# The 64-row passes of a mixture-of-experts stage, run last instead of between the 232- and 200-row passes

### What does this kernel compute?

```python
logits = (h @ w_router + b_router)
top_val, top_idx = lax.top_k(logits, 4)          # 4 of 32 experts for each token
gates = jax.nn.softmax(top_val, axis=-1)
...
act = clamped_swiglu(xb @ w_gu[e] + b_gu[e])     # xb: the rows of expert e, 1024 -> 2 x 1024
y = act @ w_dn[e] + b_dn[e]                      # 1024 -> 1024
...
x = x + sum over the 4 experts of gate * y
gate = jax.nn.sigmoid(rmsnorm(x, norm_ple_g[i]) @ w_ple_gate[i])
x = x + gate * (p[i] @ w_ple_proj[i])
return rmsnorm(x, norm_final_g)
```

### What was edited?

One place in one tuple: the class 64 moves from behind 232 to the end.

```diff
-WIDTHS = (96, 108, 112, 120, 128, 232, 64, 200, 192, 168, 144, 136)
+WIDTHS = (96, 108, 112, 120, 128, 232, 200, 192, 168, 144, 136, 64)
```

### Where does the old version spend its time?

The page is one execution under the profiler, slowest core; times in us unless marked ns, Lnnn a source line. Parts: engine busy times, 40 slices in busy tenths (PEclk is TensorE's granted clock), DMA queues, the critical chain, the costliest instruction groups (busy, mean ns, idle before and its releaser), DMA issues.

```text
span 2143.2 us, 56799 instructions
## 1 busy us (share of the span) xinstructions
PE 2101.0 (98%) x23506; PEld 1747.5 (82%) x23506; DVE 1000.6 (47%) x2164; ACT 369.4 (17%) x768; POOL 600.5 (28%) x905
## 2 busy tenths in 40 slices
PE   9999999999799999999999999999999999999998
PEld 7545566544488999999999999899999999999443
DVE  4665467534644545454444442442223433343574
ACT  3120166501411101010000000010000000000444
POOL 0466678300123131313122120132112222222420
PEclk9999999999999999999999999999999999999999
DMA  5100011512399999999999985797667888885741
GB/s 213 46 19 13 6 61 39 194 53 75 108 410 416 418 416 420 412 375 366 351 348 348 338 332 206 287 412 269 231 228 262 299 313 303 306 315 199 256 157 40
DMA packets 101821, 528.25 MB, mean 246 GB/s; under 512 B 22328, under 2 KB 26216, under 8 KB 49616
## 3 DMA queue, kind: packets, MB, share of 16 engines
q1 hardware_dynamic: 76896, 465.58, 57.4%
q0 software_dynamic: 24816, 61.12, 8.3%
HBM read 496.06 MB, written 27.30 MB: 244 GB/s over the span
## 4 chain that ended last, share of the span: by engine, by line
PE 91%; DVE 3%; issue 2%; ACT 2%; DMA 1%; POOL 1%; POOLq 0%; DVEq 0%; SPq 0%; ACTq 0%
PE ps L1999 23%; PE ps L1996 20%; PE ps L2014 19%; PE ps L1703 5%; PE ps L2074 3%; PE ps L2027 3%; PE ps L1808 3%; PE ps L1692 3%; PE ps L1815 2%; PE ps L1722 1%; PE ps L1654 1%; PE ps L1788 1%; PE ps L1756 1%; PE ps L1687 1%; DVE x L1537 1%
## 5 line engine op out<-in xcount | busy, mean ns | idle before, releaser
L1999 PE MATMUL ps<-xT,wg 128*64 128x108 f32 (+5 forms) x10752 | 504.0, 256 | 9.4 <-issue 6.2
L1999 PEld LDWEIGHTS ps<-xT,wg 128*64 128x64 f32 x10752 | 500.4, 138 | 13.1 <-issue 13.1
L1996 PE MATMUL ps<-xT,wg 128*128 128x144 f32 (+5 forms) x3072 | 429.7, 303 | 0.0
L1996 PEld LDWEIGHTS ps<-xT,wg 128*128 128x128 f32 x3072 | 426.6, 190 | 2.0 <-issue 0.6
L2014 PE MATMUL ps<-actT,wd 128*64 128x108 f32 (+9 forms) x5376 | 410.7, 274 | 0.4 <-issue 0.4
L2014 PEld LDWEIGHTS ps<-actT,wd 128*64 128x64 f32 (+1 forms) x5376 | 406.5, 152 | 1.4 <-issue 0.6
L1504 DVE TENSOR_SCALAR gb<-ps,bcur 128x256 f32<-128x256 f32 x264 | 127.8, 484 | 470.8 <-PE ps L1996 245.7
L925 ACT ACTIVATE sg<-gb 128x256 f32<-128x256 f32 x264 | 110.1, 417 | 1209.8 <-DVE gb L1504 1209.8
L642 POOL DMA_INDIRECT xg<-normalised_rows,rowc x184 | 178.3, 969 | 74.0 <-issue 45.7
L672 POOL COPY rowc<-rowq 128x8 uint32 (+1 forms) x34 | 6.4, 189 | 581.8 <-DVE xT L1478 579.4
L1517 DVE STREAM_TRANSPOSE yb<-ps 128x1024 f32<-128x1024 f32 x27 | 33.7, 1250 | 290.6 <-PE ps L2014 290.6
(11 more groups left out here) (428 smaller groups left out, 1986.9 us busy)
## 6 DMA issues: line engine op xcount, KB each, us to landing
wg<-in_w_gu SPq DMA_DIRECT2D x264, 1024.0 KB, 7.4
wd<-in_w_dn SPq DMA_DIRECT2D x132, 1024.0 KB, 7.7
expert_rows<-yb POOLq DMA_DIRECT2D x60, 128.0 KB, 5.9
expert_rows<-yb POOLq DMA_DIRECT2D x28, 160.0 KB, 5.3
hT<-in_x_cm SPq DMA_DIRECT2D x8, 512.0 KB, 7.3
cumb<-gate_sums SPq DMA_DIRECT2D x4, 1024.0 KB, 4.7
x<-in_x_tm SPq DMA_DIRECT2D x1, 4096.0 KB, 12.4
wout<-in_w_out SPq DMA_DIRECT2D x1, 4096.0 KB, 21.0
```

The lines of the kernel that those rows point to most:

```text
L1996: ins = m.matmul(ps[:, f % 2, g_ * W:g_ * W + w], wg[:, f, k, g_, :], xT[:, k, 0:w], start=(k == 0), stop=(k == KT - 1))
L1999: ins = m.matmul(ps[c:c + 64, f % 2, g_ * W:g_ * W + w], wg[:, f, k, g_, c:c + 64], xT[:, k, 0:w], start=(k == 0), stop=(k == KT - 1))
```

### How long did it take before?

| | us |
|---|---|
| median of 3 runs | 2144.84 |
| lowest and highest run | 2142.67, 2151.13 |
| the profiled execution's own time | 2144.75 |
| span of its trace | 2143.2 |
| PE busy | 2101.0 (98%) |
| DVE, POOL, ACT busy | 1000.6, 600.5, 369.4 |

### What was expected?

PE was taken as the bound, busy 2101.0 of 2143.2 us, so a later first block shifts the end. 2144.75 + 6.7 (stores) + 1.6 (clock) = 2153.05, say 2153.0 us; range 2146.0 to 2158.5, 8 times in 10.

### Did it help?

The edit cost 0.58% of the run time.

The changed kernel took 2159.59 us (median of nine runs, 2154.41 to 2161.28), the kernel before 2145.29 us (median of nine, 2142.67 to 2151.13). The ratio is 1.0058, 95% interval 1.0045 to 1.0071: slower by 0.58%, or 12.4 us on 2145.29 (9.7 to 15.2). The profiled execution of the changed kernel has an own time of 2155.39 us and a span of 2153.8 us, against 2144.75 and 2143.2 us before: 10.6 us more. These two traces are compared here.

What follows compares the result with a forecast made beforehand.

Steps and rivals of the forecast that it cites:

- PE's products: In all passes: nothing added or removed, the same 33 passes with the same widths; 0 us.
- the code waits: First 64-row pass, now behind 136 rows: still runs new code, waits stay; 0 us, bounds -7.38 and +2.05.
- the middle: Where 200 rows now follow 232: weights are asked for half a pass ahead, nothing won or lost; 0 us.
- The stores: After the last down product: the stores land later because that product is shorter; +6.7 us, bounds +2.9 and +7.8.
- the bulk keeps its time: SP's 7 MB at the last pass's end: last stores land 24.42 us after its issue, so 7.79 us later after the product.
- the smaller store: Last pass's store: 4 x 64 KB instead of 4 x 160 KB, 0.39 MB less, saves 1.1 us.
- The clock: Ahead of the first block's turn: PE idles some 8 us and its granted clock falls; +1.6 us, bounds 0 and +7.1.
- Code waits that go with the place: First 64-row pass: its 7.38 us came from its surroundings and vanish behind 136 rows; 2145.6 us, chance 0.10.
- POOL's order only: Last stores: held by POOL's order, not the bulk; +2.9 instead of +6.7, 2149.2 us or 2147.6 without clock; chance 0.15.
- The clock down through the whole first gate product: L2065 and first 16 records of L2074: clock stays down, 7.1 us instead of 1.6; 2158.6 us, chance 0.13.
- Ready sooner: Last stores: nothing holds them, they follow the results, ACT's copy saves 1.0 us; 2143.7 us, chance 0.05.
- What would show it: Changed kernel's trace: stores landing 16 to 17 us after last down product, L2058 some 8 us before L2065, clock below 1.00.

Runs made afterwards that it cites:

- b_twoloops: Kernel before with PE's loop of the 64-row class written twice, so its second pass runs code of its own: 2154.26 against 2147.35 us, ratio 1.0037.
- a_mid: Changed kernel with the 64-row class between those of 144 and 136, late but not last: 2146.91 against 2147.35 us for the kernel before, ratio 1.0000.
- three further traces: The changed kernel run again three times, unedited, each with another trace: 2158.54, 2155.43 and 2160.43 us.
- The early bulk: SP's bulk issued part by part during the last gate and up: changed kernel ratio 1.0002, kernel before 0.9978; with first-needed loads first, 1.0008 and 0.9979.
- a_early2: Changed kernel with SP's bulk issued part by part during the last pass, wpp and ppT first, wpg last: 2150.26 against 2146.13 us, ratio 1.0008.
- a_fill: Changed kernel with 40 more PE products, results unread, between L2058 and L2065: 2156.04 against 2149.17 us for the kernel before, ratio 1.0032.

### Why the prediction missed the side, by its own steps

The forecast was 2153.0 us, within 0.5%. The mechanism was right, but the sum of 8.3 us was too small: the two traces differ by 10.6 us, 9.6 of them from L1940 on, and the ratio says 12.4 us. That is slower by just over 0.5%, on which stood 0.23. By the ratio on 2144.84 us the time is 2157.3 us, inside the range; the median of this chip's nine runs lies 1.1 us above its upper end.

- **PE's products, the code waits, the middle: 0 each.** Right. The first 64-row pass takes 29.52 us in its new place and 29.50 in the old; 200 rows follow 232 at once. `b_twoloops` shows that the waits are code, and `a_mid` that the place in the middle doesn't count. The Trainium skill ("Runtime: NRT & Kernel Launch", section "Instruction fetch mechanics") says that crossing into a new block of code is mostly hidden, and that a taken branch to a page outside the current two forces a fetch. The traces agree with neither here: a first pass through new code pays 5.9 to 8.5 us, and the second pass, which jumps back over 80 KB of code, shows no wait and no packets in the queue q8 of the earlier trace rows.
- **The stores: +6.7 taken, bounds +2.9 and +7.8; 7.9 measured.** This is the first step that failed, in one of its terms. That the bulk keeps its time was right: 2001.40 - 1977.13 = 24.27 us from its issue to the landing, 24.42 before. The 1.1 us that the smaller store was to save didn't show. The stores wait for the bulk to be through, and this is what the 24 us measure (24.2 to 24.8 in the three further traces); that they carry less saved 0.15 us here, which is within that spread. The upper bound, which left the saving out, was the right value. That POOL's order alone holds them doesn't fit: they are issued 5.45 us after L1940, where that rival had 5.4, and then take 10.36 us from the last issue to the landing, 5.37 before. The early bulk shows the cause by taking part of it away: 3.75 us in `a_early2`.
- **The clock: +1.6 taken, bounds 0 and +7.1; 2.4 measured** (2.7 to 2.9 in the three further traces). The mechanism was right, the size came from a shorter stretch. Left out was L2065, which itself runs at half (+0.87 us). The first gate product loses 1.52 us, close to the 1.6 taken; that is luck in part, as nothing in the prediction ties it to the stretch from which the 1.6 came. `a_fill` shows that the term goes with the idle time. The Trainium skill ("TensorE: Matmul & The Clock Gate", section "Why this matters for your kernels") says that an idle gap takes the array back to half rate: the traces agree with it after 9.99 us and after 3.61 us (0.50 in both); after 1.36 us the clock stayed at 1.00.
- **The rivals.** Code waits that go with the place: fell (`a_mid`, `b_twoloops`). POOL's order only: fell, by the 10.36 us and by the early bulk, though its 2.9 us are what the early bulk leaves. The clock down through the whole first gate product: fell, it was back at full inside it. Ready sooner: fell, the stores follow the bulk.
- **What would show it.** Every sign came in kind, two in another size: the stores landed 17.4 us after the last down product, where 16 to 17 were named, and L2058 was over 9.99 us ahead of L2065, where some 8 were.

From L1940 to the end the changed kernel takes 9.6 us more in the first trace and up to 10.8 in the further ones. Between that and the ratio's 12.4 us (9.7 to 15.2) lie some 2 to 3 us. Whether anything is in it stays open. So does what the stores would do without POOL's gathers for passes that don't come any more: that was not tried.

### What carries over to other kernels?

Before choosing what runs last in a loop, list what its end triggers: a bulk load issued there can hold the stores behind it, and a long last product hides that while a short one doesn't. Issue such a load piece by piece as its room comes free, and look next at what now comes last: here a filler that waited for the last piece, then POOL's own order. That the pieces first needed should come first showed in PE's timeline, but not in the ratios (1.0002 and 1.0008, 0.9978 and 0.9979). Keep an engine busy over a wait only where the added work ends before the wait does.

### What did the runs show of the hardware?

- POOL's 4 KB writes took 11.2 to 11.3 us beside SP's 7 MB and 1.8 us without it, and its 160 KB stores 5.4 and 2.9 us by the chain.
- PE standing for 3.61 us cost as much clock as standing for 9.99 us: 2.4 us in either, from the first to the second turn.
- Code that runs for the first time can be slower than the products in it: 5 blocks of 16 KB took PE 28.0 to 30.6 us in a pass that otherwise takes 22.1 us, at four places of the program.
